# Moving an add to GpSimd, bunching transposes and re-rolling a ScalarE loop in a hybrid decoder step

## The chip, the cores and the metric

The kernel runs on one core of a Trainium2 chip. The metric is the device time of one execution in microseconds, the median of three runs. The engines are TensorE (PE; its weight loads are shown as PEld), VectorE (DVE), ScalarE (ACT), GpSimd (POOL) and SyncE (SP), which only issues DMAs and waits. Each runs its own instruction stream in order; they meet at semaphores.

## The reference, cut to what matters

One inference step of one hybrid decoder layer, for a prompt of 2048 tokens (width 1024) and for 8 decode samples of one token:

```python
h = rmsnorm(x) * (1 + scale(c)) + shift(c)
z = h @ w_in                          # 3840 columns, split in 14 parts
branches = [pool_mix(pu), dilated_attention(dq, dk, dv),
            cb * conv3(cc * ch), window_attention(sq, sk, sv, sink)]
y = concat([b * silu(g) for b, g in zip(branches, gate_parts)])
x = x + gate(c) * (y @ w_out)         # w_out: 1152 x 1024
out = rmsnorm(x) * final_g
```

Keys and values of the prompt are also outputs (`dil_k_p`, `dil_v_p`, `swa_k_p`, `swa_v_p`), in token-major layout, and so are the last rows of the pooling and convolution inputs.

## The kernel before, in words

All matrix products are fp32-like: each operand is split into a high part (fp32r) and a low part, and `three()` (lines 1019 to 1022) makes three matmuls of it. There are three long stages.

**Projection, up to about 785 us.** `z` is computed transposed, 30 tiles of 128 projection columns, each for 2056 tokens in 5 groups (four of 416 tokens and one of 392), each group in its own PSUM bank and of 8 x 3 matmuls (`project`, line 1119). The finished banks are copied to `main[t % 2]` in SBUF by DVE (`evac`, plain tiles) or ACT (gate tiles). Tiles 12 to 19 are the values and keys. They are needed token-major, so PE transposes them back while it projects the next tile: one *turn* (`turn`, line 1074) is four 128x128 transposes of `main` into PSUM bank 6 or 7, in turns. A turn `n` may write its bank once ACT has copied turn `n - 2` out of it (`nat_copied`). The copy (`nat`, line 1384, to `kv_nat[n % 2]`) may run once all earlier stores out of that buffer have landed (`nat_stored`), and the store (`nat_store`, line 680) is issued by SP, in SP's order. Tiles 12 to 18 have four turns each, tile 19 has one: 29 in all. Tile 15's fourth copy is stored twice (`swa_v_dram` and `swa_v_p`).

In the same tiles 12 to 19, DVE computes one chunk each of the pooling and convolution branches (`chunk`, line 1620). PE makes its small matmul after group 2 of the next tile (`pool_matmul`). SP, at the end of its `store` for a tile, waits for that chunk (`yac_ready`) before it gets to the next tile's `nat_store`s:

```python
for n, g in turns(ts - 1) if ts >= 12 else ():
    nat_store(n, g, ts - 1)
sp.wait_ge(bank_free[4], t + 1)
...
if 0 <= ts - CHUNK0 < NCH:
    sp.wait_ge(yac_ready, n + 1)
```

On ACT, `evac` for tile `ts` first splits the next tile's weights (`split_w`, the `w_hi` cast), then makes the copies `nat(n)` of tile `ts - 1`, in order.

**Attention, about 785 to 1079 us**, is not touched by the change. POOL's last work there is the stores `mix_dram<-o_st` (`mixes`); after them its stream ends.

**Output, from about 1079 us.** 16 steps of 128 tokens. PE in step `j` (`out_step`, line 1271) makes the output product of tokens `j` in two halves of 27 matmuls and, between them, transposes the mixed attention of step `j + 1` (`turn_mix`, five transposes). It starts a step when DVE has the low part `y_lo` of its input (`y_split`) and turns when DVE has mixed (`mixed`). DVE's `window(j)` is, in this order:

- `gate_out(j - 2)`: `resid = psum * gate`, then `resid += x` (lines 1931 and 1935)
- `final_norm(j - 3)`: reciprocal, then `y_out = resid * (1 / std) * final_g` (line 1943)
- `gate_mix(j)`: two multiplies of PSUM by the gates to `y_t`, after PE's transposes
- `split_y(j)`: `y_lo = y_t - y_hi`, after ACT's cast `y_hi`
- `combine(j + 1)`: small operations, a wait for ACT's exponential of `fac` (`exp_ready`), then the mixing of three dilations to `o_mix`

ACT's order is `out_b(j)` (the cast `y_hi`), `out_a(j + 1)` (the exponential, once `arg_ready` says that its input is there), `out_c(j - 2)` (square and sum of `resid`, then a square root; then, for `j - 2 < 14`, an exponential of a constant into an unused column). ACT_TABLE_LOAD instructions are put in by the compiler where a function is not in the table that is loaded. SP stores `y_out` and loads what the next steps need; `res_load`, which refills `x_res`, waits for `res_ready`.

At the end DVE does `gate_out(15)`, `final_norm(14)`, `final_norm(15)` and the decode rows, and SP stores them.

Of the kernel before, what the change touches and what calls it, by code (L numbers as in the profile page):

```python
# [16 lines left out]
ACT = mybir.ActivationFunctionType  # L17
# [11 lines left out]
PLAIN0, GATE0, V0, K0, Q0, GATE1 = 0, 8, 12, 16, 20, 25  # L29
# [53 lines left out]
def build_program(nc, x_prompt, x_sample, c_t, w_ada, b_ada, norm_g, w_tiles, const, pool_w, pool_scale,  # L83
# [4 lines left out]
    with ExitStack() as ctx:  # L88
# [35 lines left out]
        consts = keep.put("consts", [P, C_END])  # L124
# [134 lines left out]
        fin = op.put("fin", [P, 8])  # L259
# [155 lines left out]
        def turns(t):  # L415
            return [(n, g) for n, (u, g) in enumerate(TURNS) if u == t]
# [158 lines left out]
        def out_walk(eng, step):  # L575

            step(0, 0, 0, True)
            step(1, 0, 1, True)
            with eng.Fori(1, 8) as i:
                for b in range(2):  # L580
                    step(2 * i + b, i, b, False)
# [381 lines left out]
                mixes(g)  # L963

        @block.tensor
        def _(pe):
# [102 lines left out]
                                   start=True, stop=True)  # L1071
                mm.then_inc(pool_mm, 1)

            def turn(t, at):

                pe.wait_ge(bank_free[4], t + 1)
                for n, g in turns(t)[at:at + 1]:
                    if n >= 2:
                        pe.wait_ge(nat_copied, n - 1)
                    src = main[t % 2]  # L1080
                    for x in range(4):
                        c = P * (4 * g + x)
                        m = pe.transpose(psum[:, 6 + n % 2, P * x:P * x + P], src[:, c:c + P], ident)  # L1083
                    m.then_inc(kv_t, 1)
# [34 lines left out]
            def project(t, b, ts, chunk=None):  # L1119
                pe.wait_ge(w_ready, t + 1)  # L1120
                for g, (c0, c1) in enumerate(GROUPS):
                    pe.wait_ge(bank_free[g], t)
                    for k in range(KD):
                        m = three(bank(g, c1 - c0), w_hi[b][:, k, :], w_lo[b][:, k, :],
                                  h_hi[:, k, c0:c1], h_lo[:, k, c0:c1], k == 0, k == KD - 1)
                    m.then_inc(group_done, 1)
                    if g < 4 and V0 < ts <= Q0:
                        turn(ts - 1, g)
                    if g == 2 and chunk is not None:
                        pool_matmul(chunk)  # L1130
                    if ts == GATE1:
                        sample_turns(g)
# [182 lines left out]
        def _(act):  # L1315
# [162 lines left out]
            def out_a(j, b):  # L1478
                act.wait_ge(arg_ready, j + 1)
                nc.scalar.activation(fac[:, 0:22], fac[:, 0:22], ACT.Exp).then_inc(exp_ready, 1)  # L1480

            def out_b(j, b, first):
                act.wait_ge(yt_ready, j + 1)
                if not first:
                    act.wait_ge(out_mm, j - 1)
                nc.scalar.copy(y_hi[b][:], y_t[b][:]).then_inc(yh_ready, 1)

            def out_c(j, b):
                act.wait_ge(res_ready, j + 1)
                nc.scalar.activation(junk_o[:], resid[b][:], ACT.Square, accum_out=fin[:, b:b + 1]).then_inc(sq_ready, 1)  # L1490
                act.wait_ge(sq_ready, j + 1)
                nc.scalar.activation(fin[:, 4 + b:5 + b], fin[:, b:b + 1], ACT.Sqrt, scale=1.0 / D, bias=eps).then_inc(
                    fstd_ready, 1)
                if j < 14:
                    nc.scalar.activation(fin[:, 6 + b:7 + b], consts[:, C_EPS:C_EPS + 1], ACT.Exp)

            nc.scalar.activation(dec_g[:, 0:4, :], zs_t[:, GATE0:V0, :], ACT.Silu)
            nc.scalar.activation(dec_g[:, 4:Y, :], zs_t[:, GATE1:NT, :], ACT.Silu).then_inc(dec_gate, 1)
# [1 line left out]
            for b in range(2):  # L1500
                out_b(b, b, True)
                out_a(b + 1, 1 - b)
            for j in range(2, 14):
                out_b(j, j % 2, False)
                out_a(j + 1, 1 - j % 2)
                out_c(j - 2, j % 2)
            act.wait_ge(dec_y_full, 1)
            nc.scalar.copy(ys_hi[:], dec_y[:]).then_inc(dec_y_ready, 1)
            out_b(14, 0, False)
# [15 lines left out]
        def _(dve):  # L1525
# [400 lines left out]
                dve.wait_ge(yh_ready, j + 1)  # L1926
                dve.tensor_tensor(y_lo[b][:], y_t[b][:], y_hi[b][:].bitcast(F32), ALU.subtract).then_inc(y_split, 1)  # L1927

            def gate_out(j, half, b):
                dve.wait_ge(out_mm, j + 1)  # L1930
                dve.tensor_tensor(resid[b][:], psum[:, 2 * b:2 * b + 2, :].rearrange("p a c -> p (a c)"), gate_all[:],
                                  ALU.mult).then_inc(res_gated, 1)
                dve.wait_ge(x_again[b], 16 * (half + 1))
                dve.wait_ge(res_gated, j + 1)
                dve.tensor_tensor(resid[b][:], resid[b][:], x_res[b][:], ALU.add).then_inc(res_ready, 1)

            def final_norm(j, half, b, first):
                dve.wait_ge(fstd_ready, j + 1)
# [52 lines left out]
            def window(i, b, first=False, more=True):  # L1991

                j = 2 * i + b
                if not first or i:
                    gate_out(j - 2, i - 1, b)
                    if not first or j >= 3:
                        final_norm(j - 3, i - 2 + b, 1 - b, first and j < 5)
                gate_mix(j, i, b)
                split_y(j, b)
                if more:  # L2000
                    combine(j + 1, i + b, 1 - b, False)
# [17 lines left out]
            dve.tensor_tensor(ys_lo[:], dec_y[:], ys_hi[:].bitcast(F32), ALU.subtract).then_inc(dec_y_ready, 1)  # L2019
            for b in range(2):  # L2020
                window(7, b, more=b == 0)
            gate_out(14, 7, 0)
            final_norm(13, 6, 1, False)
            dve.wait_ge(dec_mm, 1)
            for n in range(2):
# [2 lines left out]
            link(last)  # L2028
            dve.tensor_tensor(dec_r[:], dec_r[:], dec_x[:], ALU.add).then_inc(dec_res, 1)
            dve.wait_ge(y_ready, 14)  # L2030
            gate_out(15, 7, 1)
            final_norm(14, 7, 0, False)
            final_norm(15, 7, 1, False)

# [78 lines left out]
```

## Time and profile before

| | us |
|---|---|
| time, median of 3 runs | 1329.87 (1329.78 to 1330.11) |
| the profiled execution's own time | 1329.87 |
| its span, first to last instruction | 1328.2 |
| PE busy | 1255.8 (95%) |
| PE weight loads busy | 1103.1 (83%) |
| DVE busy | 671.6 (51%) |
| ACT busy | 458.7 (35%) |
| POOL busy | 147.4 (11%) |
| mean granted TensorE clock | 0.973 of full |
| chain that ended last | PE 85%, DVE 7%, DMA 3%, ACT 2%, issue 2% |

The profile is of one execution; its own time is the median, and 1.7 us of it lie outside the span. PE is the engine to look at, but the sum over the span hides that each stage has its own limit; so stages, and single steps within them, have to be read by themselves.

### The profile page before, as it was taken

Reading aid. Unit: us, or ns where it says so; the run is one execution under the profiler, and the core shown is the slowest. Engines: PE = TensorE matmul, PEld = TensorE weight load, DVE = VectorE, ACT = ScalarE, POOL = GpSimd, SP = SyncE. Lnnn points to the kernel's source line nnn. Section 1 sums busy time; section 2 is a strip of 40 time slices with the busy share of each in tenths; the row PEclk is TensorE's granted clock in tenths of the full one; section 3 lists DMA queues with packets and bytes.
Section 4 is the critical chain, followed back from the end, with each engine's and each line's share of the span. In section 5 each row is a group of like instructions: output and inputs, shape, how many; then the busy total and the mean of one; then the engine's idle time right before and its main releaser. Section 6 shows DMA issues by size and latency. Waiting matters only on the chain.

```text
span 1328.2 us, 20710 instructions
## 1 busy us (share of the span) xinstructions
PE 1255.8 (95%) x7753; PEld 1103.1 (83%) x7753; DVE 671.6 (51%) x1859; ACT 458.7 (35%) x1221; POOL 147.4 (11%) x181
## 2 busy tenths in 40 slices
PE   5488999999999999999999999999998969999996
PEld 2487999999999999999999987777775637888874
DVE  0677212110035555520013457787789547788873
ACT  1674000011101111111111147877888522444341
POOL 0122000000012112100000023413331000000000
PEclk7599999999999999999999999999999979999998
DMA  9432412121215545622114486543615384555521
GB/s 353 136 96 101 170 52 95 47 91 51 79 64 167 168 146 190 239 83 81 62 49 157 143 268 167 159 119 99 191 64 173 105 259 125 177 180 190 181 98 49
DMA packets 117068, 180.12 MB, mean 136 GB/s; under 512 B 12179, under 2 KB 86580, under 8 KB 113117
## 3 DMA queue, kind: packets, MB, share of 16 engines
q1 hardware_dynamic: 105430, 138.63, 32.5%
q0 software_dynamic: 11552, 40.36, 9.3%
q8 instruction: 52, 0.85, 0.3%
q14 instruction: 34, 0.28, 0.1%
HBM read 119.57 MB, written 59.51 MB: 135 GB/s over the span
## 4 chain that ended last, share of the span: by engine, by line
PE 85%; DVE 7%; DMA 3%; ACT 2%; issue 2%; SPq 0%; POOL 0%; DVEq 0%; ACTq 0%
PE psum L1020 22%; PE psum L1021 21%; PE psum L1022 21%; PE psum L1163 5%; PE psum L1188 5%; PE psum L1174 4%; DVE h_lo L1555 2%; DMA ada_w<-w_ada 2%; PE psum L1197 2%; DVE h_f L1551 1%; PE psum L1230 1%; PE psum L1083 1%; ACT probs L1443 1%; PE psum L1261 1%; PE psum L975 1%
## 5 line engine op out<-in xcount | busy, mean ns | idle before, releaser
L1020 PE MATMUL psum<-h_hi,w_hi 128*128 128x416 f32 (+1 forms) x1200 | 425.5, 355 | 15.6 <-DVE h_f L1603 10.3
L1021 PE MATMUL psum<-h_lo,w_hi 128*128 128x416 f32 (+1 forms) x1200 | 420.5, 350 | 0.0
L1022 PE MATMUL psum<-h_hi,w_lo 128*128 128x416 f32 (+1 forms) x1200 | 418.9, 349 | 0.0
L1020 PEld LDWEIGHTS psum<-h_hi,w_hi 128*128 128x128 f32 x1200 | 226.4, 189 | 23.4 <-issue 17.2
L1021 PEld LDWEIGHTS psum<-h_lo,w_hi 128*128 128x128 f32 x1200 | 226.4, 189 | 1.4
L1022 PEld LDWEIGHTS psum<-h_hi,w_lo 128*128 128x128 f32 x1200 | 226.2, 188 | 1.3
L1443 ACT ACTIVATE probs<-logits,stats 128x256 f32<-128x256 f32 (+1 forms) x352 | 160.7, 458 | 51.7 <-DVE stats L1839 51.2
L1768 DVE COPY main<-psum 128x416 f32<-128x416 f32 (+1 forms) x70 | 39.6, 582 | 160.0 <-PE psum L1022 160.0
L1020 PE MATMUL psum<-wo_hi,y_hi 128*128 128x512 f32 x288 | 115.6, 401 | 3.7 <-DVE y_lo L1927 3.7
L1022 PE MATMUL psum<-wo_hi,y_lo 128*128 128x512 f32 x288 | 113.8, 395 | 0.0
L1021 PE MATMUL psum<-wo_lo,y_hi 128*128 128x512 f32 x288 | 113.7, 395 | 0.0
L1839 DVE CUSTOM_DVE_ANT_0 logits<-psum,bias_dil 128x256 f32<-128x256 f32 (+1 forms) x288 | 88.0, 362 | 46.5 <-PE psum L1163 45.0
L1774 DVE COPY zs_t<-psum 128x8 f32<-128x8 f32 (+1 forms) x28 | 4.5, 161 | 185.9 <-ACT main L1411 97.5
L1174 PE MATMUL psum<-consts,probs 128*128 128x128 f32 x574 | 82.7, 282 | 0.2 <-DVE probs_t L1854 0.2
L1174 PEld LDWEIGHTS psum<-consts,probs 128*128 128x128 f32 x574 | 61.3, 141 | 25.2 <-issue 12.2
L1411 ACT ACTIVATE main<-psum 128x416 f32<-128x416 f32 (+1 forms) x45 | 23.0, 512 | 169.4 <-PE psum L1022 169.3
L1354 ACT CAST w_hi<-w_raw 128x1024 fp32r<-128x1024 f32 x30 | 31.3, 1045 | 134.0 <-PE psum L1022 134.0
L1854 DVE COPY probs_t<-psum 128x512 f32<-128x512 f32 x111 | 71.9, 683 | 6.4 <-PE psum L1174 6.4
L1388 ACT COPY kv_nat<-psum 128x512 f32<-128x512 f32 x29 | 17.0, 587 | 156.6 <-DMA dil_k_p<-kv_nat 49.1
L1188 PE MATMUL psum<-probs_t,v_dil 128*64 128x128 f32 x900 | 68.1, 285 | 0.0
L1020 PEld LDWEIGHTS psum<-wo_hi,y_hi 128*128 128x128 f32 x288 | 54.6, 190 | 16.1 <-issue 4.3
L1443 ACT ACTIVATION_READ_ACCUMULATOR probs<-logits,stats 128x1 f32 x352 | 65.9, 187 | 0.0
(256 smaller groups left out, 1516.1 us busy)
## 6 DMA issues: line engine op xcount, KB each, us to landing
w_raw<-w_tiles POOLq DMA_DIRECT2D x30, 512.0 KB, 5.1
mix_dram<-o_st POOLq DMA_DIRECT2D x36, 264.0 KB, 3.6
mix_in<-mix_dram SPq DMA_DIRECT2D x16, 594.0 KB, 4.0
gate_dram<-main SPq DMA_DIRECT2D x9, 1024.0 KB, 3.9
qk_dram<-main SPq DMA_DIRECT2D x9, 1024.0 KB, 4.9
ada_w<-w_ada SPq DMA_DIRECT2D x4, 2048.0 KB, 16.6
x_in<-x_prompt SPq DMA_DIRECT2D x16, 512.0 KB, 4.3
plain_dram<-main SPq DMA_DIRECT2D x8, 1024.0 KB, 4.0
```

The lines of the kernel that those rows point to most:

```text
L1020: pe.matmul(out, hi, mhi, start=start, stop=False)
L1021: pe.matmul(out, hi, mlo, start=False, stop=False)
L1022: return pe.matmul(out, lo, mhi, start=False, stop=stop)
L1163: m = pe.matmul(psum[:, s_bank(s) + h, 256 * x:256 * x + u.keys_n], u.q(h), u.k(h), start=True, stop=True)
L1174: m = pe.transpose(psum[:, PT_BANK + x, P * k:P * k + P], probs[n % 8][:, h, c:c + P], ident)
L1188: m = pe.matmul(psum[64 * h:64 * h + 64, OT_BANK, P * (n % 4):P * (n % 4) + P], u.v(h, back), probs_t[n % 4][:, 2 * h + y, :], start=(y == ...
L1197: m = pe.transpose(psum[:, ON_BANK, P * x:P * x + P], o_t[:, x, :], ident)
L1354: nc.scalar.copy(w_hi[b][:], w_raw[b][:]).then_inc(w_hi_ready, 1)
L1443: m = nc.scalar.activation(probs[n % 8][:, h, 0:u.keys_n], xs_[n % 4][:, h, 0:u.keys_n], ACT.Exp, scale=-1.0, bias=st[:, n % 4, 2 * h:2 * ...
L1768: last = dve.tensor_copy(main[b][:, c0:c0 + n], bank(g, n))
L1839: m = dve.tensor_tensor_reduce(out=xs_[n % 4][:, h, 0:u.keys_n], in0=psum[:, s_bank(s) + h, 256 * x:256 * x + u.keys_n], in1=u.bias(h), sc ...
L1854: dve.tensor_copy(dst[:], src).then_inc(pt_copied, 1)
```

## The change

Four edits:

1. The turns of a tile, one after each of groups 0 to 3 of the next tile before, all run after group 0, in the same order, with the same waits (`project`, `turn`).
2. The add `resid += x` goes from DVE to POOL, as a loop over the 16 steps behind the last attention store (`residual`, walked by `out_walk`), with the waits that it had.
3. The exponential of a constant at the end of ACT's `out_c` is dropped.
4. ACT's steps 2 to 13, written out before, become a hardware loop of 6 passes of two steps.

```diff
+            def residual(j, half, b, first):
+                pool.wait_ge(x_again[b], 16 * (half + 1))
+                pool.wait_ge(res_gated, j + 1)
+                nc.gpsimd.tensor_tensor(resid[b][:], resid[b][:], x_res[b][:], ALU.add).then_inc(res_ready, 1)
+
+            out_walk(pool, residual)
...
-            def turn(t, at):
+            def turn(t):
                 pe.wait_ge(bank_free[4], t + 1)
-                for n, g in turns(t)[at:at + 1]:
+                for n, g in turns(t):
                     if n >= 2:
                         pe.wait_ge(nat_copied, n - 1)
...
-                    if g < 4 and V0 < ts <= Q0:
-                        turn(ts - 1, g)
+                    if g == 0 and V0 < ts <= Q0:
+                        turn(ts - 1)
...
-                if j < 14:
-                    nc.scalar.activation(fin[:, 6 + b:7 + b], consts[:, C_EPS:C_EPS + 1], ACT.Exp)
...
-            for j in range(2, 14):
-                out_b(j, j % 2, False)
-                out_a(j + 1, 1 - j % 2)
-                out_c(j - 2, j % 2)
+            with act.Fori(1, 7) as i:
+                for b in range(2):
+                    out_b(2 * i + b, b, False)
+                    out_a(2 * i + b + 1, 1 - b)
+                    out_c(2 * i + b - 2, b)
...
-            def gate_out(j, half, b):
+            def gate_out(j, b):
                 dve.wait_ge(out_mm, j + 1)
                 dve.tensor_tensor(resid[b][:], psum[:, 2 * b:2 * b + 2, :].rearrange("p a c -> p (a c)"), gate_all[:],
                                   ALU.mult).then_inc(res_gated, 1)
-                dve.wait_ge(x_again[b], 16 * (half + 1))
-                dve.wait_ge(res_gated, j + 1)
-                dve.tensor_tensor(resid[b][:], resid[b][:], x_res[b][:], ALU.add).then_inc(res_ready, 1)
```

## Rows read from the trace of the kernel before

**Rows 1.** Busy time by engine, projection of tiles 12 to 19 and output steps.
```profile
core 0: us, PE busy (x) PEld busy (x) DVE busy (x) ACT busy (x) POOL busy (x), PEclk, DMA share, GB/s
380.00:580.00 200.00, 200.00 (x1116) 196.58 (x1115) 106.54 (x213) 26.69 (x41) 29.27 (x43) 1.00 0.48 157
1092.00:1318.00 226.00, 225.63 (x1011) 177.68 (x1011) 167.02 (x428) 82.46 (x122) 0.00 (x0) 0.99 0.46 146
```

**Rows 2.** Timeline around one turn: start us, us, engine, line, operation, idle before.
```profile
511.97 0.35 PE L1022 MATMUL psum<-h_hi,w_lo 128*128 128x416 f32 x1
...
512.79 0.35 PE L1021 MATMUL psum<-h_lo,w_hi 128*128 128x416 f32 x1
...
512.80 0.59 ACT L1388 COPY kv_nat<-psum 128x512 f32<-128x512 f32 x1 [3.86 <-PE psum L1083]
```

**Rows 3.** All transposes of line 1083: ns min/median/max, first and last start.
```profile
L1083 PEld LDWEIGHTS psum<-consts,main x116: 137/140/143, 386.8 to 562.5; 128*128 128x128 f32 x116
```

**Rows 4.** Stores of `kv_nat` issued between 504 and 508.5 us.
```profile
L694 SPq DMA_DIRECT2D dil_k_p<-kv_nat x2: 372/372/372, 504.8 to 508.0; - x2
...
DMA to landing us min/median/max: 5.1/6.3/7.5
```

**Rows 5.** Stores of `kv_nat` issued between 408 and 412.5 us.
```profile
L694 SPq DMA_DIRECT2D dil_v_p<-kv_nat x2: 372/372/372, 409.3 to 411.7; - x2
...
DMA to landing us min/median/max: 2.3/2.5/2.8
```

**Rows 6.** Stores of `kv_nat` issued between 486.7 and 488 us.
```profile
L691 SPq DMA_DIRECT2D swa_v_p<-kv_nat x1: 506/506/506, 487.5 to 487.5; - x1
...
DMA to landing us min/median/max: 2.3/2.8/3.4
```

**Rows 7.** ACT's timeline in the tiles with turns.
```profile
411.62 1.05 ACT L1354 CAST w_hi<-w_raw 128x1024 fp32r<-128x1024 f32 x1
...
504.19 0.59 ACT L1388 COPY kv_nat<-psum 128x512 f32<-128x512 f32 x1 [10.90 <-DMA dil_k_p<-kv_nat]
```

**Rows 8.** POOL and DVE side by side in the first stage, timeline.
```profile
77.41 1.19 POOL L889 TENSOR_TENSOR h_lo<-h_f,h_hi 128x384 fp32r<-128x384 f32 x1 [16.78 <-DVE h_f L1551]
...
77.76 1.26 DVE L1555 TENSOR_TENSOR h_lo<-h_f,h_hi 128x384 fp32r<-128x384 f32 x1
```

**Rows 9.** POOL's two-input operation at 512 columns: busy us, mean ns.
```profile
L889 POOL TENSOR_TENSOR h_lo<-h_f,h_hi 128x512 fp32r<-128x512 f32 x3 | 4.5, 1499 | 24.8 <-DVE h_f L1551 24.8
```

**Rows 10.** DVE's timeline in two output steps (one step and the next one's start).
```profile
1139.09 1.22 DVE L1931 TENSOR_TENSOR resid<-psum,gate_all 128x1024 f32<-128x1024 f32 x1
...
1141.74 1.29 DVE L1943 SCALAR_TENSOR_TENSOR y_out<-resid,fin,final_g_sb 128x1024 f32<-128x1024 f32 x1
1143.32 0.69 DVE L1922 TENSOR_TENSOR y_t<-psum,gates 128x512 f32<-128x512 f32 x1 [0.29 <-PE psum L1261]
...
1145.43 1.36 DVE L1927 TENSOR_TENSOR y_lo<-y_t,y_hi 128x1152 fp32r<-128x1152 f32 x1 [1.22 <-ACT y_hi L1486]
```

**Rows 11.** PE's transposes of `o_mix` in two output steps.
```profile
1142.50 0.71 PE L1261 MATMUL psum<-consts,o_mix 128*128 128x128 f32 x5
1155.53 0.71 PE L1261 MATMUL psum<-consts,o_mix 128*128 128x128 f32 x5
```

**Rows 12.** ACT's timeline in an output step: the exponential, and a square root's table load.
```profile
1147.52 0.22 ACT L1480 ACTIVATE fac<-fac 128x22 f32<-128x22 f32 x1 [2.12 <-DVE fac L1889]
...
1148.80 1.28 ACT L1492 ACT_TABLE_LOAD   x1
```

**Rows 13.** ACT's first instructions in the span.
```profile
1.37 1.28 ACT L1318 ACT_TABLE_LOAD   x1 [1.37 <-DVE c_silu L1568]
5.36 0.27 ACT L1318 ACTIVATE c_silu<-c_sb 128x72 f32<-128x72 f32 x1 [2.71 <-DMA b_mod<-b_ada]
```

**Rows 14.** The end: DVE's last add of `resid`, ACT's last square of it.
```profile
1319.08 1.23 DVE L1935 TENSOR_TENSOR resid<-resid,x_res 128x1024 f32<-128x1024 f32 x1
...
1320.34 1.06 ACT L1490 ACTIVATE junk_o<-resid 128x1024 f32<-128x1024 f32 x1 [11.11 <-DVE resid L1935]
```

More of the change, by code:

```diff
@@ L1994, in window @@
                 if not first or i:
-                    gate_out(j - 2, i - 1, b)
+                    gate_out(j - 2, b)
                     if not first or j >= 3:
@@ L2021, in _ @@
                 window(7, b, more=b == 0)
-            gate_out(14, 7, 0)
+            gate_out(14, 0)
             final_norm(13, 6, 1, False)
@@ L2030, in _ @@
             dve.wait_ge(y_ready, 14)
-            gate_out(15, 7, 1)
+            gate_out(15, 1)
             final_norm(14, 7, 0, False)
```

## The prediction

> **What bounds the kernel now.** I read the busy time by stage first, because the edits lie in two stages only. In both of them PE is busy all of the time: 200.00 of 200 us while it projects the tiles with turns, 225.63 of 226 us in the output steps [rows 1]. So an edit in either stage costs what it adds to PE's stream, or makes PE wait; work taken from DVE, ACT or POOL is worth nothing by itself. Then I read the timeline around one turn, the landing times of the stores behind the turns, and one output step on DVE, PE and ACT. The reader is to see in them how much room each engine has before PE would have to wait for it, since that room is all that hides edits 2 to 4. All sums are made against the profiled execution, whose own time of 1329.87 us is also the median, with its span of 1328.2 us.
>
> **Edit 1, the turns after group 0.** The same 29 turns are made, with the same 116 transposes [rows 3], the same copies and the same stores. A turn costs PE 0.44 us: from the matmul before it to the second one after it are 0.82 us [rows 2], less two matmul steps of 0.19 us. It is 0.44 us for four transposes in a row already, so bunching them saves no visible switching. I take 0 for that.
>
> What is added is a wait. Turn `n` needs turn `n - 2` copied out. Before, 10 us lay between those two; now nothing does. Call T the time at which PE reaches the turns of a tile. The first copy starts 0.83 us after T and takes 0.59 [rows 2], so the third turn can start at T + 1.45, where its own order would have let it start at T + 0.88. The second copy follows at about T + 1.35 to 1.4, the fourth turn starts at about T + 2.0 and ends at T + 2.5. Four turns used to cost 1.76 us. That is **0.7 us for each of the 7 tiles with four turns, 4.9 us**, if nothing else holds a copy back.
>
> Something does. The second copy of a tile goes into the buffer of the last tile's fourth copy, whose store must have landed. That store is late in every tile: SP stands at the chunk's `yac_ready`, which needs PE's small matmul after group 2, before it issues the first store; the third copy waited 10.9 us for that store [rows 7], and the fourth comes behind it. Before, the second turn came 5 us after T and its copy was needed 15 us after T, so nobody saw this. Now the copy is needed at once. The chain of SP and ACT starts at the small matmul, and from there to the next T it gets 0.44 us less (the turn after group 3 is gone), so each landing moves by +0.44 against T. T is 386.8 for the first tile [rows 3] and 511.97 for the sixth [rows 2], so 25.04 us per tile.
>
> - Sixth tile, T = 511.97: the fourth copy's store was issued at 508.0 and took 5.1 us [rows 4], landing at T + 1.1, now T + 1.6. Second copy done at T + 2.2, turns done at T + 2.7: 0.9 us lost.
> - Second tile, T = 411.84: issued at 411.7, 2.3 us [rows 5], landing at T + 2.2, now T + 2.6; the `w_hi` cast at 411.62 [rows 7] also stands in front of the first copy. Turns done at T + 3.7: 1.95 us.
> - Fifth tile, T = 487.0: this is the copy that is stored twice. The second store was issued at 487.5 and landed up to 3.4 us later [rows 6], T + 3.9, now T + 4.35. Turns done at T + 5.45: 3.7 us.
> - The first tile has no store before it: 0.7 us.
> - The three others I take like the sixth, a little worse, 1.1 us each, 3.3 us in all.
>
> Sum 0.7 + 1.95 + 3.3 + 3.7 + 0.9 = **10.55 us**. From below it is 4.9 us (copies only); from above 14.2 us, if those three and the sixth all lose what the second does. Queued behind the waiting turn are the matmuls of group 1, and all else behind them; nothing of that catches up, because PE has no idle time to give back.
>
> **Edit 2, the add on POOL.** DVE loses 16 adds. Its step has 13.03 us [rows 11], of which it waits 0.29 for PE [rows 10], a loop of 12.74 us. From the end of the multiply (1140.31) to `y_out` (1141.74) are 1.43 us, of which about 0.1 stay, so the loop falls to about 11.4 us. PE had no wait for it: the input of the next step, `y_lo`, was ready at 1146.79 [rows 10], and PE reached it at 1143.2 + 6.2 = 1149.4 (half a step is (13.03 - 0.71) / 2) [rows 11]. The gain is 0, hidden behind PE.
>
> POOL's add at 1024 columns isn't in the trace. Its two-input operation took 1.19 us at 384 [rows 8] and 1.50 at 512 [rows 9]; the line through both gives 2.8 us, an upper bound, since DVE ran beside it. From below I take DVE's own 1.23 us [rows 14], as no row shows POOL faster than DVE at the same work. I take 2.3, nearer to POOL's rows. ACT's square of `resid` comes after 1147.52 [rows 12], POOL's add is over by about 1144, so in the loop it is covered by more than 3 us; uncovered it would cost 2.3 per step. SP's `res_load` behind `res_ready` moves by the same 2 to 3 us, in a step of 13. At the **end** nothing covers it: the last add ended at 1320.31 and the square started 0.03 us later [rows 14]. Multiply done at 1318.98; DVE goes straight on to `y_out(14)`, 1.28 us, until 1320.36.
>
> The two engines can't run such operations together. POOL's operation ran from 77.41 to 78.60, DVE's one started at 77.76, took 1.26 us and ended at 79.02, 0.42 after POOL's [rows 8]; it had waited. The Trainium skill says so too (SBUF — State Buffer, Who interferes with whom): a DVE instruction with two SBUF inputs and a GpSimd one that reads SBUF take turns for whole instructions, first come first served. By that rule `y_out` and the add can't overlap; if they could, the tail would be the add's own excess, about 1.0 us, and the sum 11.6 us.
>
> So POOL's last add, if DVE is first, runs from 1320.4 to 1322.7, and square, root and `y_out(15)` follow 2.35 us later than before: **+2.35 us**. If POOL is first it is about +1.0 here. I take DVE first: it has only a reciprocal of 0.16 in between, but the two are within 0.1 us of each other, and this is the choice I trust least.
>
> **Edits 3 and 4, ACT.** The exponential of a constant kept the table change away from `out_a`. Without it the change moves in front of the real exponential; there are still two per step, 1.28 us each. Whether it is seen depends on whether the load waits with its function. At the start, a load ran at 1.37 while its function waited for a DMA until 5.36 [rows 13]: it does not wait. In the step, ACT idles 2.12 us between the cast `y_hi` and the exponential [rows 12], and a load of 1.28 fits in there. Price 0. If it did wait, DVE's loop would be 11.4 + 1.28 = 12.7 us, still under 13.03, so 0 again. The Trainium skill gives more for a change of table (ScalarE: Activation LUTs, What ACT_TABLE_LOAD costs), about 2.66 us with the drain. By that the loop would be 14.1 us. The trace disagrees: the function before began 1.3 us after its load wherever it had its input. The hardware loop adds branches to an ACT that is busy 82 of 226 us [rows 1]; 0, at most some tenths per pass, inside the same idle time.
>
> **Sum.** 10.55 + 2.35 = 12.9 us: 1329.87 + 12.9 = **1342.8 us**. Its own range, with the three tiles from 0.7 to 1.95 and the tail from 1.0 to 2.8, is 1340 to 1347.
>
> **The rivals.**
>
> - *Only the copies cost.* The landings come earlier against T than I think, for example because SP gets to the stores sooner. 4.9 + 2.35: 1337.1 us. For it: in two of three rows shown the landing is within 2.2 us of T. Against it: they are after T already before the change.
> - *POOL goes first in every step.* Then `y_out` waits for the add: it ends at 1140.4 + 2.3 + 1.15 = 1143.85 instead of 1143.03, and DVE's loop is 13.55 us, 0.5 over PE's step. After 2.6 us of room are used up, 14 steps lose 14 x 0.5 - 2.6 = 4.4 us. With 10.55 and a tail of 1.0: 1345.8 us. With 2.8 us per add the loop is 14.05, and the time 1353.
> - *The table change is exposed at more than its row's price*, a loop of 14.1 us: 12 steps lose 12 x 1.1 - 2.6 = 10.6 us; about 1353.
> - *The bunched turns cost nothing*, because PE's queue already holds the matmuls of group 1 and the waits are absorbed. Only the tail is left: 1332.2 us, no measurable change.
> - *Faster.* Each visit to the turns costs PE more than its transposes, in a way that the matmuls' modelled ends hide. Four visits become one, so 21 visits are saved. It decides once a visit costs over 0.25 us more and the waits are not there; at 0.35 us: -7.4 + 2.35, 1324.8 us. Against it: a turn with everything around it is 0.44 us.
>
> **How the numbers follow.** A change within 0.2% (2.7 us) can't be told from none. Chances: my forecast 0.52; only the copies 0.17; POOL first 0.15; table exposed 0.03; turns free 0.08; faster 0.05. Slower by over 0.2% is then 0.87, within 0.2% 0.08, faster 0.05. The range goes from a little under the second case to a little above the third, 1335 to 1349, and leaves out the free turns, the faster case and the two at 1353.
>
> **What would show it.** After the change the profile should show PE waits at line 1083 for ACT's copy of `kv_nat`, twice per tile, the longest in the tile after the value tile stored twice, and ACT's copies waiting for stores close behind T; the projection stage longer by about 10 us. In the output stage PE's period should stay at 13.03 us, DVE should idle about 1.6 us per step for PE, the table load should stand between `y_hi` and the exponential, and POOL should show adds of 2.2 to 3.6 us (with their wait for `y_out`). At the end, `resid` should be ready about 2.35 us later. I am wrong if PE waits for `y_lo` in the output steps, or if the turns show no wait.

## The result, and the profile after

The changed kernel takes 1352.28 us (median of 4 runs, 1349.32 to 1354.24), the kernel before 1329.99 us beside it (4 runs, 1329.78 to 1330.80). The ratio is 1.0158, 95% interval 1.0146 to 1.0170: 22.3 us slower at the medians. The record lists 17 further executions of the changed kernel: all 21 take between 1349.32 and 1354.87 us, with a median of 1351.31. The profiled execution took 1354.87 us with a span of 1353.1 us, 24.9 us over the span of 1328.2 us before.

The first view is the windows view after, columns as in [rows 1], for the same two lengths of the same two stages. PE was busy all of the time in both [rows 1]; now it stands still for 6.3 of 200 us and for 7.5 of 226 us. That is less than what was lost: matmuls are recorded at 0.35 us and start 0.19 us apart, so a wait of PE shows only where it is longer than that overlap.

```profile
380.00:580.00 200.00, 193.74 (x1057) 187.75 (x1056) 102.12 (x205) 25.32 (x39) 28.82 (x42) 0.99 0.45 151
1105.00:1331.00 226.00, 218.48 (x967) 169.01 (x968) 176.67 (x412) 74.31 (x102) 35.90 (x15) 0.99 0.47 146
```

**Where the time went.** Four instructions that both kernels have cut the span into five stretches: ACT's first and last copy of `kv_nat`, PE's first and last transpose of `o_mix`. These are the rows of the kernel after that the cut rests on (starts in us at the ends of "first to last"), from the views of all copies and all transposes of one tile:

```profile
L1395 ACT COPY kv_nat<-psum x29: 586/587/592, 387.6 to 575.0; 128x512 f32<-128x512 f32 x29
...
L1268 PE MATMUL psum<-consts,o_mix x80: 270/272/473, 1100.0 to 1310.1; 128*128 128x128 f32 x80
```

Worked out in the same way for every kernel that ran (one profiled execution each; the experiments follow below):

| us | to the first copy | turns | attention | output steps | end |
|---|---|---|---|---|---|
| before | 387.6 | 175.9 | 523.5 | 199.2 | 42.0 |
| **after** | 387.6 | **187.4** | 525.0 | **210.1** | 43.0 |
| turns only | 387.0 | 185.2 | 523.7 | 199.5 | 42.0 |
| turns, stores early | 387.7 | 178.7 | 522.5 | 198.8 | 42.0 |
| add on POOL only | 388.3 | 175.7 | 524.0 | 202.5 | 43.1 |
| add on POOL, `y_out` first | 388.2 | 175.9 | 522.9 | 201.4 | 44.8 |
| loop, no exponential | 389.1 | 175.9 | 523.2 | 202.5 | 42.0 |
| no exponential only | 387.4 | 175.9 | 521.5 | 200.2 | 41.9 |
| loop with exponential | 389.4 | 175.9 | 522.0 | 199.9 | 42.0 |
| after, `y_out` first | 388.7 | 184.5 | 523.3 | 199.5 | 44.6 |
| after, unrolled | 388.8 | 185.0 | 522.4 | 202.7 | 43.0 |
| after, turns spread | 389.4 | 175.9 | 523.3 | 210.5 | 43.1 |
| decode early | 388.3 | 175.9 | 523.4 | 201.2 | 40.3 |

The change costs 11.5 us in the turns, 10.9 in the output steps and 1.0 at the end. The 1.5 us in attention I give no cause: no edit touches that stretch, and it took from 521.5 to 524.0 us in the others. Such scatter, 2 to 2.5 us, is in the first and the fourth column too, so only larger differences are read from one execution. This one lies 2.6 us over its kernel's median, those of e2 and e3 1.2 and 1.4 us over theirs.

**The turns.** The view of all transposes of the turns' line answers to [rows 3]: the first starts where it did, the last 10.9 us later. The line under it adds up the idle time that ended with ACT's copies (us, times), weight loads and matmuls together. The second fence has the same idle time by engine, from the waits between 380 and 620 us (us in total, times, longest):

```profile
L1090 PEld LDWEIGHTS psum<-consts,main x116: 137/140/144, 386.8 to 573.4; 128*128 128x128 f32 x116
...
  ACT kv_nat L1395: 15.9, 26
```
```profile
PEld psum L1090 <- ACT kv_nat L1395: 9.7, 15, 1.4
...
PE psum L1090 <- ACT kv_nat L1395: 6.2, 11, 1.1
```

PE's timeline in the second tile with turns shows one burst of four. Its gaps are waits for ACT's copies, and ACT's timeline beside it says what the copies wait for, which answers to [rows 2, 7]:

```profile
412.50 1.28 PE L1090 MATMUL psum<-consts,main 128*128 128x128 f32 x8
414.55 0.66 PE L1090 MATMUL psum<-consts,main 128*128 128x128 f32 x4 [0.78 <-ACT kv_nat L1395]
416.10 0.66 PE L1090 MATMUL psum<-consts,main 128*128 128x128 f32 x4 [0.90 <-ACT kv_nat L1395]
...
417.16 0.55 PE L1029 MATMUL psum<-h_hi,w_lo 128*128 128x416 f32 x1
417.51 0.55 PE L1027 MATMUL psum<-h_hi,w_hi 128*128 128x416 f32 x1
...
420.82 0.35 PE L1029 MATMUL psum<-h_hi,w_lo 128*128 128x416 f32 x1
```
```profile
412.48 0.59 ACT L1395 COPY kv_nat<-psum 128x512 f32<-128x512 f32 x1 [1.92 <-DMA dil_v_p<-kv_nat]
412.96 1.05 ACT L1361 CAST w_hi<-w_raw 128x1024 fp32r<-128x1024 f32 x1
413.91 0.59 ACT L1395 COPY kv_nat<-psum 128x512 f32<-128x512 f32 x1
415.46 0.59 ACT L1395 COPY kv_nat<-psum 128x512 f32<-128x512 f32 x1 [0.96 <-DMA dil_v_p<-kv_nat]
```

The third copy waits for a store (the brackets), as forecast, and the `w_hi` cast stands before the second. What I had not forecast is the end of the burst: from 416.5 to about 420 us the matmuls start 0.35 us apart instead of 0.19. The windows view names the reason, the granted clock (8th figure):

```profile
410.00:415.00 5.00, 4.20 (x27) 3.62 (x25) 4.03 (x9) 2.58 (x4) 0.00 (x0) 1.00 0.61 205
415.00:420.00 5.00, 4.11 (x17) 3.72 (x16) 4.69 (x9) 0.59 (x1) 0.00 (x0) 0.67 0.00 0
420.00:425.00 5.00, 5.00 (x28) 4.95 (x27) 0.00 (x0) 0.00 (x0) 0.00 (x0) 0.98 0.01 3
```

Added up over the matmuls behind the burst, 1.65 us are lost on top of the burst itself, against 0.08 behind each of the others. A granted clock of 0.67 as the mean of that window says that it was at the lower of the two levels, 1.2 GHz, for most of it.

**The output steps.** The timelines of DVE, POOL and ACT over one pass of the loop (two steps), against [rows 10, 12]:

```profile
1132.13 1.36 DVE L1933 TENSOR_TENSOR y_lo<-y_t,y_hi 128x1152 fp32r<-128x1152 f32 x1 [2.58 <-ACT y_hi L1493]
...
1139.19 1.22 DVE L1937 TENSOR_TENSOR resid<-psum,gate_all 128x1024 f32<-128x1024 f32 x1
...
1140.51 3.52 DVE L1946 SCALAR_TENSOR_TENSOR y_out<-resid,fin,final_g_sb 128x1024 f32<-128x1024 f32 x1
1143.96 0.68 DVE L1928 TENSOR_TENSOR y_t<-psum,gates 128x512 f32<-128x512 f32 x1
...
1146.06 1.36 DVE L1933 TENSOR_TENSOR y_lo<-y_t,y_hi 128x1152 fp32r<-128x1152 f32 x1 [1.22 <-ACT y_hi L1493]
...
1152.75 1.22 DVE L1937 TENSOR_TENSOR resid<-psum,gate_all 128x1024 f32<-128x1024 f32 x1
```
```profile
1140.55 2.40 POOL L969 TENSOR_TENSOR resid<-resid,x_res 128x1024 f32<-128x1024 f32 x1 [12.65 <-DVE resid L1937]
```
```profile
1129.65 1.28 ACT L1493 ACT_TABLE_LOAD   x1 [10.90 <-DVE y_t L1929]
1130.94 1.16 ACT L1493 CAST y_hi<-y_t 128x1152 fp32r<-128x1152 f32 x1
...
1144.87 1.16 ACT L1493 CAST y_hi<-y_t 128x1152 fp32r<-128x1152 f32 x1 [7.78 <-DVE y_t L1929]
1146.04 1.28 ACT L1487 ACT_TABLE_LOAD   x1
1148.15 0.22 ACT L1487 ACTIVATE fac<-fac 128x22 f32<-128x22 f32 x1 [0.82 <-DVE fac L1895]
```

Two things are to be seen. `y_out` takes 3.52 us where it took 1.29 [rows 10]: the add on POOL has gone first, and what is recorded as the busy time of `y_out` is mostly a wait for it. The recorded starts don't show who went first: here `y_out` starts 0.04 us ahead of the add, in the other steps 0.02 to 0.13 us behind it. The lengths do: the add takes its 2.40 us, and `y_out` ends 3.47 to 3.49 us after the add's start (3.41 in the last step). So it is in all 15 steps; the groups by form from 1138 to 1346 us (busy, mean ns, idle before):

```profile
L1946 DVE SCALAR_TENSOR_TENSOR y_out<-resid,fin,final_g_sb 128x1024 f32<-128x1024 f32 x15 | 51.0, 3398 | 1.3
L969 POOL TENSOR_TENSOR resid<-resid,x_res 128x1024 f32<-128x1024 f32 x15 | 35.8, 2389 | 181.5 <-DVE resid L1937 181.5
```
And in one step of each pass a table load stands in front of the cast `y_hi`, after the wait for `y_t`, so DVE waits 2.58 us for `y_hi` instead of 1.22. DVE's multiply comes 13.56 us after the last one in a step without that load (1139.19 to 1152.75) and 14.83 in one with it (the next is at 1167.58): 28.4 us per pass, against 26.06 in which PE could do it [rows 11]. PE now waits for `y_lo`, which it hardly did before. Three waits between 1085 and 1353 us, the last of them that of the six table loads, and then the one wait of the kernel before:

```profile
PEld psum L1027 <- issue: 12.8, 6, 4.1
PE psum L1027 <- DVE y_lo L1933: 10.8, 6, 3.7
ACT L1493 <- DVE y_t L1929: 48.4, 6, 10.9
```
```profile
PE psum L1020 <- DVE y_lo L1927: 3.7, 1, 3.7
```

**The end**, the timeline against [rows 14]. `y_out(15)` starts 5.38 us after the last multiply; before it started 4.30 after it (1317.75 to 1322.05).

```profile
1341.57 1.22 DVE L1937 TENSOR_TENSOR resid<-psum,gate_all 128x1024 f32<-128x1024 f32 x1 [10.03 <-PE psum L1029]
...
1342.88 2.34 POOL L969 TENSOR_TENSOR resid<-resid,x_res 128x1024 f32<-128x1024 f32 x1 [22.55 <-DVE resid L1937]
1342.90 3.39 DVE L1946 SCALAR_TENSOR_TENSOR y_out<-resid,fin,final_g_sb 128x1024 f32<-128x1024 f32 x1
...
1346.95 1.28 DVE L1946 SCALAR_TENSOR_TENSOR y_out<-resid,fin,final_g_sb 128x1024 f32<-128x1024 f32 x1
```

### The profile page after: what moved, and what is told of

Same layout as the page of the kernel before. It is cut to its first block, busy times and chain, and to the rows that moved or that the text cites. A ratio compares the mean times of both kernels' runs of the same rounds, so it can differ in the third digit from the quotient of the medians.

```text
span 1353.1 us, 20719 instructions
## 1 busy us (share of the span) xinstructions
PE 1265.4 (94%) x7753; PEld 1105.8 (82%) x7753; DVE 682.9 (50%) x1843; ACT 452.0 (33%) x1204; POOL 186.0 (14%) x197
## 4 chain that ended last, share of the span: by engine, by line
PE 64%; issue 16%; DMA 8%; DVE 7%; ACT 3%; POOL 2%; SPq 1%; POOLq 0%; ACTq 0%; DVEq 0%
PE psum L1027 15%; PE psum L1028 15%; PE psum L1029 15%; PE psum L1170 5%; PE psum L1195 5%; PE psum L1181 4%; DMA dil_v_p<-kv_nat 2%; DVE h_lo L1561 2%; DMA dil_k_p<-kv_nat 2%; DMA ada_w<-w_ada 2%; PE psum L1204 2%; POOL resid L969 1%; DVE h_f L1557 1%; PE psum L1237 1%; ACT probs L1450 1%
## 5 line engine op out<-in xcount | busy, mean ns | idle before, releaser
L1181 PEld LDWEIGHTS psum<-consts,probs 128*128 128x128 f32 x574 | 62.1, 142 | 25.3 <-issue 13.5
L969 POOL TENSOR_TENSOR resid<-resid,x_res 128x1024 f32<-128x1024 f32 x16 | 38.2, 2390 | 213.6 <-DVE resid L1937 213.6
```

The source lines that it names most:

```text
L969: nc.gpsimd.tensor_tensor(resid[b][:], resid[b][:], x_res[b][:], ALU.add).then_inc(res_ready, 1)
L1181: m = pe.transpose(psum[:, PT_BANK + x, P * k:P * k + P], probs[n % 8][:, h, c:c + P], ident)
```

## The experiments

The theory after the result: the turns cost about 10 us by themselves, and the rest comes from two delays in the output steps, POOL's add ahead of `y_out` and a table load at the head of the loop, which together overrun the room that each alone would mostly fit in. The rivals: the output steps lose to one of the two alone, or to the loop's own overhead. Each group of kernels ran beside its own runs of the kernel before.

### One edit at a time

**e1: the turns alone.** Kernel before with

```diff
-                    if g < 4 and V0 < ts <= Q0:
-                        turn(ts - 1, g)
+                    if g == 0 and V0 < ts <= Q0:
+                        turn(ts - 1)
```

> The kernel before with edit 1 alone (all turns of a tile after group 0). Theory (PE waits at the turns for ACT's copies, which wait for late stores): the tiles with turns take about 11 us more, as in the changed kernel (its last turn was 10.9 us later), the rest as before, so 1340 to 1343 us in all. Rival (only the latency of the copies counts): 5 us, 1335 us. Rival (part of the changed kernel's loss at the end of attention comes from edit 1): the attention stage is also 2 us longer, 1343 to 1345 us.

1340.97 us (4 runs) beside 1331.23 (22 runs), ratio 1.0077 [1.0060, 1.0094]: +9.7 us. The seven periods from burst to burst (a burst is the row of turns of one tile) were 25.52, 27.09, 25.52, 25.60, 28.92, 25.98 and 25.54 us instead of 25.04, so the tiles lost 0.5, 2.1, 0.5, 0.6, 3.9, 0.9 and 0.5. The clock fell here too, once, but behind another burst: the fifth, that of the value tile stored twice (granted clock 0.72 in the window from 495 to 500 us), for 1.65 us of its 3.9. The output steps are untouched. Alone, this edit costs nearly what was forecast for it.

**e2: the add on POOL alone.** Kernel before with

```diff
+            def residual(j, half, b, first):
+                pool.wait_ge(x_again[b], 16 * (half + 1))
+                pool.wait_ge(res_gated, j + 1)
+                nc.gpsimd.tensor_tensor(resid[b][:], resid[b][:], x_res[b][:], ALU.add).then_inc(res_ready, 1)
+            out_walk(pool, residual)
...
-                dve.wait_ge(x_again[b], 16 * (half + 1))
-                dve.wait_ge(res_gated, j + 1)
-                dve.tensor_tensor(resid[b][:], resid[b][:], x_res[b][:], ALU.add).then_inc(res_ready, 1)
```

> The kernel before with edit 2 alone (the residual add on POOL). Theory (POOL gets the shared access first, y_out waits for the add): y_out takes 3.4 us in place of 1.3 in each step, DVE's step is 13.55 us and sets PE's pace once 2.6 us of room are used up: 4 to 5 us, and about 1 us at the end: 1335 to 1336.5 us. Rival (the loss in the changed kernel's output steps needs the table load in front of y_hi): PE's period stays 13.03, only the end costs, 1331 us.

1334.01 us (7 runs) beside 1331.23, ratio 1.0025 [1.0014, 1.0037]: +2.8 us at the medians, 3.3 by the ratio. POOL went first here too; its timeline and DVE's in one step:

```profile
1141.27 2.39 POOL L969 TENSOR_TENSOR resid<-resid,x_res 128x1024 f32<-128x1024 f32 x1 [12.09 <-DVE resid L1938]
```
```profile
1139.97 1.22 DVE L1938 TENSOR_TENSOR resid<-psum,gate_all 128x1024 f32<-128x1024 f32 x1
1141.30 3.45 DVE L1947 SCALAR_TENSOR_TENSOR y_out<-resid,fin,final_g_sb 128x1024 f32<-128x1024 f32 x1
```

A DVE loop of some 13.5 us overruns PE's 13.03 by 0.5 per step, and the room of 2.6 us (the time that `y_lo` lay ready before PE came for it) takes the first of it.

**e3: no exponential, and the loop. e4: no exponential alone.** Kernel before with these lines removed, and in e3 with the loop of the change as well:

```diff
-                if j < 14:
-                    nc.scalar.activation(fin[:, 6 + b:7 + b], consts[:, C_EPS:C_EPS + 1], ACT.Exp)
```

> The kernel before with edits 3 and 4 (no exponential of a constant, ACT's steps in a hardware loop). Theory (at the head of the loop the table is not the same from both sides, so the first cast y_hi of each pass gets a table load in front, which waits with it): 6 loads at the line of the cast, y_lo 1.3 us later in every second step, DVE's two steps take 2 x 12.74 + 1.3 = 26.8 us against PE's 26.06, so 6 x 0.75 - 2.6 = 2 us lost: 1332 us. Rival (loads hidden as long as DVE does the add itself): 1330 us.

> The kernel before with edit 3 alone (no exponential of a constant, ACT's steps written out). Theory (a table load does not wait with its function, so the load for the real exponential runs while ACT idles between y_hi and it): no change, 1330 us, and no load in front of y_hi. Rival (the load is exposed behind DVE's arguments): DVE waits 1.3 us more per step for ACT, DVE's step is 14.0 us, 12 x 1.0 - 2.6 = 9 us: 1339 us.

e3: 1332.98 us (10 runs) beside 1331.23, ratio 1.0013 [1.0004, 1.0023]. e4: 1330.77 (10 runs), ratio 0.9997 [0.9988, 1.0007]. So the constant's exponential as such was worth nothing. With the loop, six loads appear at the cast, one in each pass of the loop; the view of line 1486 of e3:

```profile
L1486 ACT CAST y_hi<-y_t x16: 1151/1157/1162, 1090.5 to 1293.4; 128x1152 fp32r<-128x1152 f32 x16
L1486 ACT ACT_TABLE_LOAD  x6: 1283/1283/1283, 1118.4 to 1253.9; - x6
```

The cost is 1.75 us at the medians and not six times 1.28. With the add still on DVE the loop takes 12.74 us [rows 10, 11] and the load makes it 26.76 us per pass, 0.7 over PE's 26.06; six passes less the room of 2.6 give 1.6.

### What puts the load there, and who goes first

**e5: the loop alone**, the exponential kept in it.

```diff
-                if j < 14:
+                if not isinstance(j, int) or j < 14:
...
-            for j in range(2, 14):
-                out_b(j, j % 2, False)
-                out_a(j + 1, 1 - j % 2)
-                out_c(j - 2, j % 2)
+            with act.Fori(1, 7) as i:
+                for b in range(2):
+                    out_b(2 * i + b, b, False)
+                    out_a(2 * i + b + 1, 1 - b)
+                    out_c(2 * i + b - 2, b)
```

> The kernel before with edit 4 alone: ACT's steps in a hardware loop, the exponential of a constant kept in every step. Theory (the load in front of y_hi comes from a table that differs between entry and back edge of the loop; with the exponential at the end of each pass both sides hold the exponential's table): no load at the line of the cast, time as before, 1330 to 1331 us. Rival (the loop itself, by its branches or its unknown start, costs): 6 loads in front of y_hi, 1333 us as with edits 3 and 4 together.

1330.04 us (10 runs) beside 1330.05 (16 runs), ratio 0.9998 [0.9988, 1.0008], and no load at the cast: the loop's branches cost nothing that can be told. Neither edit has the load without the other. The traces fit one reading: in e3 the loop is entered with the exponential's table loaded and re-entered after a square root, so a load is placed before the first ACT instruction of the body, a cast; with the exponential kept at the end of each step, both ways in have the same table. That this is the compiler's reason was not tested beyond these three kernels and e7.

**e6: the changed kernel, with `y_out` first.** POOL's add also waits until the step's `y_out` is done.

```diff
             def residual(j, half, b, first):
                 pool.wait_ge(x_again[b], 16 * (half + 1))
+                if not first or j:
+                    pool.wait_ge(y_ready, j)
                 pool.wait_ge(res_gated, j + 1)
```

> The changed kernel, with POOL's add made to wait also until DVE's y_out of the step before is written. Theory (the add taken first makes y_out 3.4 us long, and this with the load in front of y_hi makes DVE's two steps 28.4 us): y_out takes 1.3 us again, DVE's two steps are about 2 x 11.5 + 1.3 and PE's period is 13.03 again in all steps. The loss in the output steps is gone but for 2.4 us at the end: 1342 to 1344 us. Rival (the load in front of y_hi alone sets the pace): every second step stays at 14 us or more, 1350 us. Rival (POOL's add now blocks something else, y_lo above all): y_lo over 2 us.

1342.41 us (4 runs) beside 1330.05, ratio 1.0092 [1.0075, 1.0109]. The one wait takes about 10 us off the changed kernel. DVE's and POOL's timelines in a step:

```profile
1137.03 1.28 DVE L1948 SCALAR_TENSOR_TENSOR y_out<-resid,fin,final_g_sb 128x1024 f32<-128x1024 f32 x1
```
```profile
1138.45 2.40 POOL L971 TENSOR_TENSOR resid<-resid,x_res 128x1024 f32<-128x1024 f32 x1 [14.08 <-DVE y_out L1948]
```

All six loads still stand before the cast, and the output steps take 199.5 us, as before the change: a load that waits costs nothing once DVE has the add's time back. The end is 2.6 us longer, the price of an add that starts only when `y_out` is over.

**e7: the changed kernel with its steps unrolled** (the edit of e5 undone in it).

> The changed kernel with ACT's steps written out again (edits 1, 2 and 3). Theory (the two delays on DVE's loop add up: each alone cost 2 to 3 us, since most of it went into DVE's room of 2.6 us, and both together lose that room once only): no load in front of y_hi, all steps at 13.5 us, 9.7 + 2.8 us over before, 1343 to 1345 us. Rival (the loop adds nothing here, POOL's add explains the output steps by itself): 1350 us or more.

1344.49 us (4 runs) beside 1330.05, ratio 1.0110 [1.0088, 1.0131]. No load at the cast, `y_out` at 3.3 to 3.5 us, output steps 202.7 us. So the load is worth 1352.28 - 1344.49 = 7.8 us where POOL goes first (7.4 by the output steps alone, 210.1 less 202.7), 1.75 us where the add is on DVE (e3), and nothing that can be told where `y_out` goes first (e6).

**e10: e2 with the wait of e6. e11: all of the change but the turns.**

> The kernel before with edit 2 alone and POOL's add waiting for y_out, the order that the prediction took for granted. Theory: y_out 1.3 us, PE's period 13.03 us, and 2.4 us at the end (the add comes behind y_out(14)): 1332.4 us. Rival (POOL's later add delays something in the loop): more than 1333.5 us.

> The changed kernel without edit 1 (edits 2, 3 and 4). Theory (the output steps lose by the meeting of POOL's first-come add and the load in front of y_hi, whatever the turns do): 6 passes x (13.55 + 14.85 - 26.06) - 2.6 = 11.4 us, 1.1 us at the end: 1342 to 1343 us, where the two edits alone, 2.8 and 1.8 us, would sum to 1335. Rival (they only sum): 1335 us, and the rest of the changed kernel's loss comes from the turns.

e10: 1333.74 us (10 runs, 1331.1 to 1337.15) beside 1330.52 (21 runs), ratio 1.0023 [1.0013, 1.0034], where I expected 1332.4. It can't be told from e2 by its time. By its time the rival came true (more than 1333.5), but the trace does not bear it out. The end is 44.8 us instead of 43.1, which accounts for 2.8 us. In the steps PE has no wait for DVE between 1100 and 1320 us; its period is 13.14 us from the fourth step on, as in e9, whose loop is that of the kernel before and has no work on POOL, against 13.03 in the executions profiled of the kernel before, e1, e4, e5, e6 and e8. So the output steps of 201.4 us (201.2 in e9) come from matmuls that followed one another 0.8% more slowly, at a granted clock of 1.00 as in the others; why they did stays open.

e11: 1342.42 us (4 runs) beside 1330.52, ratio 1.0085 [1.0069, 1.0100]: +11.9 us. This tells the two theories apart. Were the two delays independent, e2 and e3 would add up to 2.8 + 1.75 = 4.6 us; together they cost 11.9, and the interval begins at 9.2. The room of 2.6 us is there once. Less e2, the load is worth 9.1 us here (8.0 by the output steps, 210.5 less 202.5), beside the 7.8 of e7.

### The late stores, and another order of the end

**e8: the turns alone, two stores early.** Kernel before with the edit of e1, and on SP the first two stores of the turns ahead of the wait for `yac_ready` (`yac_store` is that wait and the chunk's store, as a function):

```diff
-                    sp.wait_ge(yac_ready, n + 1)
-                    sp.dma_start(yac_dram[...], yac[:]).then_inc(yac_stored, 16)
...
-                for n, g in turns(ts - 1) if ts >= 12 else ():
-                    nat_store(n, g, ts - 1)
+                for x, (n, g) in enumerate(turns(ts - 1) if ts >= 12 else ()):
+                    if x == 2:
+                        yac_store(ts - 1 - CHUNK0)
+                    nat_store(n, g, ts - 1)
```

> The kernel before with edit 1, and with SP's order mended: the first two stores of a tile's turns go ahead of the wait for the chunk's result, so that kv_nat is free long before the next tile's turns. Theory (half or more of edit 1's loss is the late stores): PE waits 0.6 us per tile for the copies alone, the bursts take 2.3 to 2.4 us each, and the clock has no reason to fall after them: 4 to 5 us over before, 1335 to 1336 us. Rival (the stores' landing is not what holds the copies): bursts up to 4 us as before, 1340 us.

1333.56 us (7 runs) beside 1330.05, ratio 1.0026 [1.0014, 1.0037]: +3.5 us where e1 has +9.7. Every burst is now 2.17 or 2.18 us from its first transpose to the next matmul (4.0 in the changed kernel's second tile), every period 25.52 us. PE in the second tile, where e1 and the changed kernel had three pieces with gaps of 0.8 to 0.9:

```profile
412.63 1.03 PE L1087 MATMUL psum<-consts,main 128*128 128x128 f32 x8
413.90 1.14 PE L1087 MATMUL psum<-consts,main 128*128 128x128 f32 x8 [0.24 <-ACT kv_nat L1392]
```

What is left, 7 x 0.48 = 3.4 us, is the copies' own latency. So about 6 of the 9.7 us hang on stores that are issued late. The clock did not fall in this execution, which would put its 1.65 us among those 6.

**e9: the decode rows' last steps early.** From the end's timeline: nothing of `dec_r` needs the last tile, yet its scaling (1.27 us) and its store come last. Kernel before without the exponential, these instructions ahead of the last `gate_out`, and the store of `y_sample` ahead of the last two of `y_out`:

```diff
+            dve.wait_ge(dec_std, 1)
+            link(dve.reciprocal(dec_small[0:NS, 11:12], dec_small[0:NS, 10:11]))
+            dve.scalar_tensor_tensor(dec_r[:], ..., ALU.mult, ALU.mult).then_inc(dec_out, 1)
             dve.wait_ge(y_ready, 14)
```

> The kernel before with edit 3 and with the last decode operations (reciprocal, final product, store of y_sample) moved ahead of DVE's last gate_out, into the 8 us in which DVE waits for PE. Theory (the last store issued, y_sample, ends the kernel 2.2 us after the last y_prompt landed): the end comes 2 us earlier, 1328 us against 1330. Rival (the end is set by y_prompt's landing and the closing waits anyway): within 0.5 us of before.

1329.13 us (11 runs) beside 1330.52, ratio 0.9989 [0.9980, 0.9998]. It is the one kernel faster than both, by 1.4 us, under the 0.2% that a change must have to be told from none. The end is 1.7 us shorter in the profile (40.3 against 42.0), 2 were expected.

## Why the prediction was right or wrong

Forecast: 1342.8 us, range 1335 to 1349. Measured: 1352.28. The side was right, the size was not, and the time lies 3.3 us beyond the range. Two rivals of the prediction name 1353 us; both are near by luck, as one has adds of 2.8 us (they took 2.39) and the other a load dearer than its row's 1.28. The forecast's own inner range, put at 1340 to 1347, reaches 1345.8 by the terms it names.

**What bounds the kernel: held.** Both stages had PE busy throughout, and what they lost shows in PE's stream, as waits and as 1.65 us at the lower clock; the 1.0 us at the end is not PE's.

**Edit 1, 10.55 us: held in the sum, less so inside it.** Measured 9.7 us (e1), and 10.9 in the changed kernel between the first transpose and the last. The mechanism is as written, PE behind ACT's copies and these behind late stores, and e8 shows it by taking the stores away. The copies alone were sized 0.7 us a tile and cost 0.48. The three tiles that I took "a little worse" at 1.1 lost 0.5, 0.6 and 0.5 in e1 and 0.6, 1.3 and 1.2 in the changed kernel. The value tile stored twice was forecast at 3.7; its waits cost 2.2 (e1, 3.9 less 1.65 for the clock) and 2.5 us (the changed kernel). The lower clock was in no step of mine and made up for part of what I had put too high, so the closeness of 9.7 to 10.55 is in part luck.

**Edit 2, "I take DVE first": this is the step that failed.** In all 15 output steps whose `y_out` meets an add, POOL went first; the rows above show `y_out` lasting 3.3 to 3.5 us and the add its undisturbed 2.4, as long as in e6, where it runs behind `y_out`. The rest of the step was sound. The add takes 2.39 us, 2.3 was taken, between the bounds of 1.23 and 2.8. The two engines do exclude one another: 2.40 us of add and 1.28 us of `y_out` make 3.68, and `y_out` ended 3.48 us after the add began (1144.03 less 1140.55), where side by side they would have ended after 2.4. The 3.52 us of `y_out` agree with the rule of the Trainium skill cited ahead (SBUF — State Buffer, Who interferes with whom) that one of the two blocks for the whole of the other's instruction. So the order mattered, and I had not worked it out: DVE had a reciprocal of 0.16 us between the multiply and `y_out`, POOL had nothing between them. That counting speaks for POOL fits all 15 steps, but the starts lie so close (-0.04 to 0.13 us) that no row I had could have settled it; both orders had to be priced together with the load. The rival with its loop of 13.55 us and 1345.8 us is what e7 measured: a multiply every 13.5 us in most steps, and 1344.49. I had given it a chance of 0.15. The end came out as that rival had it too, +1.1 us for its +1.0.

**The forecast as a kernel.** Where `y_out` is forced to go first (e6), the rest of the prediction can be tried: 1342.41 us for a forecast of 1342.8, output steps without loss, an end 2.6 us longer for 2.35. That the two times agree so closely is in part luck, by the sizes inside edit 1.

**Edits 3 and 4, "it does not wait" and a load only in front of the exponential: failed too.** There are still two loads per step, four in a pass, as forecast; what failed is the place of one of them. The load of [rows 13] and those ahead of the exponential in the unrolled steps do run ahead of their function's wait, and cost nothing (e4, e7). But the loop needs a load before its first cast, and there it waits for `y_t` in all six passes (10.90 us in the first, 7.4 to 7.6 in the others). I priced that case ("If it did wait, DVE's loop would be 11.4 + 1.28 = 12.7 us, still under 13.03, so 0 again."), correctly for a DVE that has lost its adds: e6 shows just that 0. It held only under the choice of edit 2. With POOL first the load found the room used up and cost 7.8 us. The sum treated two choices as independent which share one piece of room. The price of a load was right: 1.28 us, and the cast began 1.29 us after the load's start. Of the 2.66 us of the Trainium skill (ScalarE: Activation LUTs, What ACT_TABLE_LOAD costs) the trace shows the load itself and no drain on top of it, here as before.

**Worked out again.** Per pass 2 x 13.56 + 1.28 = 28.4 us against 26.06: 6 x 2.34 - 2.6 = 11.4 us in the steps, 10.9 measured in the profile; with 9.7 for the turns and 1.1 for the end it is 22.2 us, for 22.3 measured, closer than executions that lie up to 5 us apart can bear. The expected sign that PE's period would stay at 13.03 us failed, and "I am wrong if PE waits for `y_lo`" came true, in six passes.

## What to carry to other kernels

Room that hides one delay hides only one: two edits that each cost nothing or little have to be priced together when they lean on the same idle time, under each order that the engines may take. Where the forecast hangs on which of two engines comes first to something they can't share, and their starts lie within some tenths of a us, price both orders; or settle it in the kernel, as the one wait of e6 does for 10 us. When steps are rolled into a loop, ask what state (a loaded table) the body is entered with and what it leaves, since a difference can be paid at the head of every pass, as it was here in all six.

## What the runs showed that I had not expected

- **PE's clock can fall behind a short stretch of waits.** In the changed kernel it fell behind the second burst (4.0 us long, gaps of 0.78 and 0.90 us), in e1 behind the fifth (4.0 us, gaps of 0.73 and 1.14): matmuls of 416 columns then started 0.35 us apart instead of 0.19 for about 3.5 us, at a granted clock of 0.67 and 0.72 in that 5 us window, 1.65 us lost. Behind other bursts just as long it stayed (4.2 us, gaps of 0.78 and 1.15, in the changed kernel and in e7; 4.0 us, gaps of 0.92 and 0.74, in e6), as behind all short ones. It fell behind two of the eight long bursts (3.7 to 4.2 us) of e1, e6, e7 and the changed kernel. What decides it between those is open; a wait of PE can cost more than its length.
- **A table load waited in one place and not in another.** Ahead of the exponential it ran as soon as ACT was free; at the head of the loop it began only after ACT's wait for `y_t`, 48.4 us in six loads.
- **A blocked DVE operation is recorded as busy.** `y_out` shows 3.3 to 3.5 us for 1.28 us of work. In the busy totals of a profile such a wait looks like work; it is seen only against the same operation undisturbed.
